# A hybrid decoder layer on eight cores: two projection items begun in the feed, two engines' loads, redrawn orders

### What is the reference?

```
xn   = rms_norm(x, norm_g)                       # (2048, 1024)
proj = xn @ w_in                                 # q k v g_attn b c h g_conv
q, k = partial_rope(q), partial_rope(k)          # 8 query heads, 2 key/value heads of 64
attn = softmax(q k^T / 8, window 128, a sink per head) @ v
y_attn = attn * silu(g_attn)
y_conv = b_gate * conv3(c_gate * h_in) * silu(g_conv)
h   = x + concat(y_attn, y_conv) @ w_out
out = rms_norm(h, final_g)
```

### What was edited?

The first two items behind the feed, G0 and G1, are divided by k. Their weights of k 0 and 1 (128 KB for each k, both items) are loaded by SyncE right behind the feed's own loads of that k, split by ScalarE and VectorE behind that k's split, and multiplied by `early(k)` behind `feed(k)`: six matmuls each. The weights of k 2 to 7 (192, 192 and 384 KB) are loaded by GpSimd in three transfers, once x of k 4 has landed; SyncE goes from the feed straight to the third item. G0 is split at column 640 in place of 512. The sums of squares are reduced ahead of `feed(7)`, `r` is spread within G0 and copied ahead of the copies of k, and the lists of the three engines behind the feed are put in another order. What is computed is the same.

The diff, cut to its core; further down, the lists of ScalarE and VectorE are interchanged in the same manner without other content:

```diff
+EARLY = 2
+EARLY_ITEMS = 2
+FIRST_PART = 5 * P
+ITEMS_AFTER = 4
...
+        def columns(j):
+            return EARLY * P if j < FEED + EARLY_ITEMS else 0
+        early_raw = w_raw[:, FEED:FEED + EARLY_ITEMS]
+        early_split = w_split[:, FEED // 2:FEED // 2 + EARLY_ITEMS]
+        def landed(j):
+            if j == FEED + 1:
+                return second_in, 16
+            return w_in_sbuf[j % RAW], 16 * ((j - FEED) // RAW + (0 if j % RAW in (FEED, FEED + 1) else 1))
...
-                if j == FEED:
-
-                    sp.dma_start(w_raw[:, slot, 0:HALF], w_items[j, :, 0:HALF]).then_inc(first_half_in, 16)
-                    sp.dma_start(w_raw[:, slot, HALF:], w_items[j, :, HALF:]).then_inc(w_in_sbuf[slot], 16)
-                else:
-                    sp.dma_start(w_raw[:, slot], w_items[j]).then_inc(w_in_sbuf[slot], 16)
...
+                if k < EARLY:
+                    sp.dma_start(early_raw[:, :, rows], w_items[FEED:FEED + EARLY_ITEMS, :, rows]
+                                 .rearrange("j p c -> p j c")).then_inc(early_in[k], 16)
             for j in range(FEED, N):
-                load_w(j)
+                if j >= FEED + EARLY_ITEMS:
+                    load_w(j)
...
+            pool.wait_ge(x_in[ITEMS_AFTER], 16)
+            c0 = columns(FEED)
+            pool.dma_start(early_raw[:, 0, c0:FIRST_PART], w_items[FEED, :, c0:FIRST_PART]).then_inc(first_half_in, 16)
+            pool.dma_start(early_raw[:, 0, FIRST_PART:], w_items[FEED, :, FIRST_PART:]).then_inc(first_rest_in, 16)
+            pool.dma_start(early_raw[:, 1, c0:], w_items[FEED + 1, :, c0:]).then_inc(second_in, 16)
...
+            def split_early(k):
+                rows = slice(k * P, (k + 1) * P)
+                act.wait_ge(early_in[k], 16)
+                act.activation(early_split[:, :, 0, rows], early_raw[:, :, rows], ACT.Copy).then_inc(early_hi, 1)
             def split_first():
-                j = FEED
+                c0 = columns(FEED)
                 act.wait_ge(first_half_in, 16)
-                act.activation(w_split[:, split_slot(j), 0, 0:HALF], w_raw[:, j % RAW, 0:HALF], ACT.Copy)\
+                act.activation(early_split[:, 0, 0, c0:FIRST_PART], early_raw[:, 0, c0:FIRST_PART], ACT.Copy)\
                     .then_inc(first_half_hi, 1)
-                act.wait_ge(w_in_sbuf[j % RAW], 16)
-                act.activation(w_split[:, split_slot(j), 0, HALF:], w_raw[:, j % RAW, HALF:], ACT.Copy)\
+                act.wait_ge(first_rest_in, 16)
+                act.activation(early_split[:, 0, 0, FIRST_PART:], early_raw[:, 0, FIRST_PART:], ACT.Copy)\
                     .then_inc(w_hi, 1)
             def split_w(j):
-                act.wait_ge(w_in_sbuf[j % RAW], 16 * ((j - FEED) // RAW + 1))
+                act.wait_ge(*landed(j))
                 if j - SPLIT >= FEED:
                     act.wait_ge(proj_done, proj_count(j - SPLIT))
                 elif split_slot(j) < FEED // 2:
                     act.wait_ge(fed, KT)
-                act.activation(w_split[:, split_slot(j), 0], w_raw[:, j % RAW], ACT.Copy).then_inc(w_hi, 1)
+                c0 = columns(j)
+                act.activation(w_split[:, split_slot(j), 0, c0:], w_raw[:, j % RAW, c0:], ACT.Copy).then_inc(w_hi, 1)
...
             start()
             split_feed(0)
+            split_early(0)
             split_feed(1)
+            split_early(1)
             split_feed(2)
             split_feed(3)
             square_x(0)
             split_first()
             split_w(G[1])
             split_w(H[0])
+            copy_r()
             copy_k(0)
             split_w(C[0])
-            copy_r()
             copy_k(1)
             copy_k(2)
+            tanh(G[0])
             copy_q(0)
             copy_q(1)
+            split_w(H[1])
             high_v(0)
-            split_w(H[1])
             high_v(1)
-            high_v(2)
             split_w(B[0])
             split_w(C[1])
             split_w(G[2])
-            tanh(G[0])
             split_w(H[2])
+            high_v(2)
             high_q(0, 0)
             high_q(0, 1)
+            first_tap(0)
             high_q(1, 0)
-            first_tap(0)
             high_q(1, 1)
+            high_k(0)
+            high_k(1)
             tanh(G[1])
             split_w(B[1])
...
+            def split_early(k):
+                rows = slice(k * P, (k + 1) * P)
+                dve.wait_ge(early_hi, k + 1)
+                dve.tensor_tensor(early_split[:, :, 1, rows], early_raw[:, :, rows],
+                                  early_split[:, :, 0, rows].bitcast(F32), ALU.subtract).then_inc(early_lo, 1)
...
             clear()
             split_feed(0)
+            split_early(0)
             split_feed(1)
+            split_early(1)
             split_feed(2)
             split_feed(3)
             split_feed(4)
             add_squares(3)
             fold_squares()
             split_feed(7)
+            mean_square()
             split_first()
-            mean_square()
             split_w(G[1])
             split_w(H[0])
+            negate_sinks()
+            scale_out(G[0])
             split_w(C[0])
-            scale_out(G[0])
             scale_out(G[1])
             copy_rope()
             rotate_k()
             rotate_q()
+            split_w(H[1])
+            split_w(B[0])
+            split_w(C[1])
+            scale_out(H[0])
+            split_w(G[2])
+            conv_input(C[0])
+            split_w(H[2])
             low_v(0)
...
             weigh(0, 2)
+            weigh(1, 3)
             add_means(1, 3)
-            weigh(1, 3)
...
+            def early(k):
+                for part, ready in enumerate((early_hi, early_lo)):
+                    pe.wait_ge(ready, k + 1)
+                    for j in range(FEED, FEED + EARLY_ITEMS):
+                        for w, v in PASSES[2 * part:2 + part]:
+                            pe.matmul(bank(j), w_split[:, split_slot(j), w, k * P:(k + 1) * P],
+                                      (x_hi, x_lo)[v][:, k, HALO:], start=k == 0 and w == 0 and v == 0, stop=False,
+                                      skip_group_check=True)
             def product(j, k0, k1):
-                if j == FEED and k0 == 0:
+                if j == FEED and k0 == EARLY:
                     pe.wait_ge(first_half_lo, 1)
-                elif k0 == 0 or j == FEED:
+                else:
                     pe.wait_ge(w_lo, j - FEED + 1)
-                if k0 == 0:
-                    if released(j):
-                        pe.wait_ge(*released(j))
+                if released(j):
+                    pe.wait_ge(*released(j))
                 n = SPAN[ITEMS[j][0]]
                 for k in range(k0, k1):
                     for i, (w, v) in enumerate(PASSES):
                         mm = pe.matmul(bank(j), w_split[:, split_slot(j), w, k * P:(k + 1) * P],
                                        (x_hi, x_lo)[v][:, k, W - n:],
-                                       start=k == 0 and i == 0, stop=k == KT - 1 and i == 2)
+                                       start=k == 0 and i == 0, stop=k == KT - 1 and i == 2,
+                                       skip_group_check=True)
                 if k1 == KT:
...
             warm_up()
             feed(0)
+            early(0)
             feed(1)
+            early(1)
             feed(2)
             feed(3)
             feed(4)
             feed(5)
             feed(6)
+            sums()
             feed(7)
-            sums()
-            product(G[0], 0, 4)
-            product(G[0], 4, 8)
+            product(G[0], 2, 5)
             spread_r()
-            product(G[1], 0, 8)
+            product(G[0], 5, 8)
+            product(G[1], 2, 8)
             turn_rope()
             product(H[0], 0, 8)
             product(C[0], 0, 8)
             turn_q(0)
             turn_q(1)
             product(H[1], 0, 8)
+            product(B[0], 0, 8)
             turn_k()
-            product(B[0], 0, 8)
             product(C[1], 0, 8)
             product(G[2], 0, 8)
             scores(0)
             product(H[2], 0, 8)
+            product(B[1], 0, 8)
             scores(1)
-            product(B[1], 0, 8)
             product(C[2], 0, 8)
+            scores(2)
             turn_p(0)
-            scores(2)
             product(G[3], 0, 8)
+            scores(3)
             product(H[3], 0, 8)
-            scores(3)
+            values(0)
             turn_p(1)
-            values(0)
             product(B[2], 0, 8)
             product(C[3], 0, 8)
+            turn_p(2)
             values(1)
-            turn_p(2)
             product(A[0], 0, 8)
             product(A[1], 0, 8)
             turn_p(3)
```

More of the change, by code:

```diff
@@ L99 @@
 TH = 4
-HALF = D_MODEL // 2
+EARLY = 2
+EARLY_ITEMS = 2
+FIRST_PART = 5 * P
+ITEMS_AFTER = 4
 STEPS_CONV = CONV_K
@@ L207, in hybrid_layer @@
         q_in = [sem(f"q_in{k}") for k in range(KT)]
+        early_in = [sem(f"early_in{k}") for k in range(EARLY)]
```

(149 more changed lines are left out.)

### What did one profiled run look like?

One profiled execution on the slowest core, in us unless ns is written; L12 is line 12 of the kernel. 1 busy time (PEld: TensorE's weight loads), 2 busy tenths in 40 slices (PEclk: granted clock), 3 DMA queues, 4 the chain that ended last, 5 costly groups with the idle time before them and its releaser, 6 DMA issues.

```text
span 127.5 us, 2757 instructions; the slowest of 8 cores (124.7 to 127.5 us)
## 1 busy us (share of the span) xinstructions
PE 118.1 (93%) x823; PEld 110.5 (87%) x823; DVE 96.1 (75%) x183; ACT 80.7 (63%) x173; POOL 19.6 (15%) x33
## 2 busy tenths in 40 slices
PE   4987999989899999999999999999999999999920
PEld 4975888878899999999999999999998988888910
DVE  1344778963789999879797989999789899980560
ACT  4145797734989969641988889995873455602440
POOL 3000000001140000204006122545660000000110
PEclk9999999999999999999999999999999999999998
DMA  3659979999999889993307856837410000000044
GB/s 74 158 126 305 313 189 250 146 310 372 318 341 329 260 314 320 308 321 81 154 0 186 307 166 188 285 99 239 144 41 3 3 0 0 0 0 5 0 165 167
DMA packets 13375, 22.27 MB, mean 175 GB/s; under 512 B 1552, under 2 KB 8880, under 8 KB 13360
## 3 DMA queue, kind: packets, MB, share of 16 engines
q1 hardware_dynamic: 13072, 21.89, 56.7%
q10 hardware_dynamic: 288, 0.20, 0.5%
HBM read 21.04 MB, written 1.05 MB: 173 GB/s over the span
## 4 chain that ended last, share of the span: by engine, by line
PE 69%; SPq 15%; DMA 7%; ACT 2%; issue 2%; DVE 1%; POOLq 0%; ACTq 0%; DVEq 0%
PE ps_proj L1173 43%; PE ps_s L1259 9%; DMA w_raw<-in_w_items 7%; SPq L350 6%; PE ps_t L1259 4%; SPq L353 4%; PE ps_s L1229 3%; SPq L351 3%; PE ps_o L1252 3%; PE ps_r L1259 2%; PE ps_o L1259 2%; PE ps_t L1240 1%; SPq L343 1%; SPq L344 1%; DVE w_split L729 1%
## 5 line engine op out<-in xcount | busy, mean ns | idle before, releaser
L1173 PE MATMUL ps_proj<-x_hi,w_split 128*128 128x256 f32 (+1 forms) x320 | 60.2, 284 | 0.5 <-DVE w_split L729 0.4
L1173 PEld LDWEIGHTS ps_proj<-x_hi,w_split 128*128 128x128 f32 x320 | 50.5, 190 | 1.1 <-issue 0.9
L1173 PE MATMUL ps_proj<-x_lo,w_split 128*128 128x256 f32 (+1 forms) x160 | 45.1, 282 | 0.0
L729 DVE TENSOR_TENSOR w_split<-w_raw,w_split 128x1024 fp32r<-128x1024 f32 x27 | 32.3, 1219 | 2.3 <-ACT w_split L463 1.9
L1173 PEld LDWEIGHTS ps_proj<-x_lo,w_split 128*128 128x128 f32 x160 | 30.4, 190 | 0.1
L463 ACT ACTIVATE w_split<-w_raw 128x1024 fp32r<-128x1024 f32 x27 | 27.5, 1055 | 2.1 <-DMA w_raw<-in_w_items 1.1
L1135 PE MATMUL ps_s<-w_split,x_hi 128*128 128x512 f32 x32 | 10.3, 404 | 1.5 <-ACT w_split L446 1.5
L716 DVE TENSOR_TENSOR w_split<-w_raw,w_split 128x512 fp32r<-128x512 f32 x8 | 5.5, 689 | 4.9 <-ACT w_split L446 4.8
L1259 PE MATMUL ps_s<-w_split,mix_hi 128*128 128x512 f32 x32 | 9.2, 393 | 0.0
L446 ACT ACTIVATE w_split<-w_raw 128x512 fp32r<-128x512 f32 x8 | 5.0, 627 | 6.5 <-DMA w_raw<-in_w_items 6.5
L400 POOL TENSOR_TENSOR x<-x,r_all 128x256 f32<-128x256 f32 x4 | 4.7, 1165 | 25.2 <-DVE x L834 25.2
(11 more groups left out here) (147 smaller groups left out, 211.9 us busy)
## 6 DMA issues: line engine op xcount, KB each, us to landing
w_raw<-in_w_items SPq DMA_DIRECT2D x27, 512.0 KB, 7.9
w_raw<-in_w_items SPq DMA_DIRECT2D x10, 256.0 KB, 7.5
x<-in_x_t SPq DMA_DIRECT2D x8, 192.0 KB, 7.1
w_raw<-in_w_items SPq DMA_DIRECT2D x8, 128.0 KB, 6.5
h<-in_x_own SPq DMA_DIRECT2D x1, 1024.0 KB, 9.9
x<-in_g_final SPq DMA_DIRECT2D x1, 512.0 KB, 6.2
out<-h SPq DMA_DIRECT2D x2, 256.0 KB, 2.4
out<-h SPq DMA_DIRECT2D x1, 320.0 KB, 2.6
```

The lines of the kernel that those rows point to most:

```text
L729: dve.tensor_tensor(w_split[:, split_slot(j), 1], w_raw[:, j % RAW], w_split[:, split_slot(j), 0].bitcast(F32), ALU.subtract).then_inc(w_l ...
L1173: mm = pe.matmul(bank(j), w_split[:, split_slot(j), w, k * P:(k + 1) * P], (x_hi, x_lo)[v][:, k, W - n:], start=k == 0 and i == 0, stop=k ...
```

### What were the times without the change?

| | |
|---|---|
| median of 2 runs | 128.19 us (127.54 to 128.85) |
| the profiled execution's own time | 129.05 us |
| its span, slowest core (all eight) | 127.5 us (124.7 to 127.5) |
| TensorE, matmuls | 118.1 us busy, 93% |
| TensorE, weight loads | 110.5 us, 87% |
| VectorE | 96.1 us, 75% |
| ScalarE | 80.7 us, 63% |
| GpSimd | 19.6 us, 15% |
| read from HBM, written | 21.04 MB, 1.05 MB |

### What was expected?

The prediction took TensorE to be bound by what lands in the first 37 us; 1.3 us of early gaps plus about 0.8 behind, less some 1.0 of new wait, gave 1.1 gained: 127.1 us, 125.8 to 128.7 in 8 of 10 cases.

### Did it help?

Change in run time: +2.2%.

| | before | after |
|---|---|---|
| median of all runs | 128.84 us (127.11 to 140.64, 10 runs) | 139.55 us (130.18 to 142.68, 12 runs) |
| ratio | | 1.0224, 95% interval 1.0138 to 1.0311 |
| span of the cores at full clock, profiled execution | 124.7 to 127.5 us | 125.4 to 129.4 us |

The account below looks back on a forecast made before the run.

Parts of the forecast that it names:

- the size of the new wait: At the last q of the feed: TensorE waits 0.3 to 2.2 us in place of 0.37, entered as some 1.0 us.
- the way to the other side: End of the feed: GpSimd's loads take their full share, last q at 29.5 us or later, VectorE late once; 129.3 us.
- The rival that the prediction priced at 129.3 us: Last q at 29.5 us or later, a redrawn order makes VectorE late once by a microsecond; no chance of its own given.
- the early products: Early feed: twelve matmuls of the two items fill about 1.5 us; 1.3 us of gaps filled or removed entered.
- the 256 KB for the early products: In the feed, ahead of k 2 to 7: a charge of 1.2 us at 217 GB/s.
- the orders: Behind engines that TensorE does not wait for: about zero, unless VectorE comes late for an earlier product.
- the bound: First 37 us: TensorE is bound by what lands; no gap behind that until the output products end.

### Why was the prediction wrong?

**The outcome and its main cause.** Forecast were 127.1 us and a gain of 1.1; measured was a ratio of 1.0224 (1.0138 to 1.0311), about 2.9 us lost. The main cause is that the 768 KB of the first two items, issued by GpSimd while SyncE's feed was still in flight, interleaved with it on the same 16 DMA engines and made the feed's last weights late: they were split at 28.3 us on average in place of 24.1. With these loads issued by SyncE behind the feed, and nothing else changed, they were split at 25.2 us, TensorE did not idle at all between 26.5 and 42 us on the four cores at full clock (1.48 us on average in the change), and the longest core at full clock took 126.1 to 126.6 us in each of four executions, where the change had 127.8 to 130.4 in every one. With 1 MB in GpSimd's queue and no early products the last weights were split at 28.7 us and the ratio was 1.041 (1.001 to 1.081); with the same kernel's loads in SyncE's queue it was 23.5 us and 1.004 (0.992 to 1.016). Issued by ScalarE in place of GpSimd at the same moment, the 768 KB cost the same: 28.5 us and 1.021 (1.015 to 1.027). What was not run is GpSimd's loads held back until the feed has landed; so these runs show the cost of loads that run beside the feed, and not that a second queue costs anything at another time.

The Trainium skill, DMA: Bandwidth & Descriptors, section "Issuing engines are not separate DMA queues", says that transfers started by different engines run on the same 16 DMA engines and interleave, and that starting them in parallel only saves sequencer time. The traces agree: between 18 and 29 us core 0 moved 2.57 MB with two queues and 2.66 MB with one.

**The step that failed: the size of the new wait.** The prediction saw this mechanism and named it as the way to the other side, but priced it too low. It set 768 KB at up to 2.3 us, by the 336 GB/s of the stage behind the feed, and entered a new wait of 1.0 us, somewhat under the middle of the 0.3 to 2.2 it gave (its own terms give 0.1 to 2.4). With that TensorE would have idled about 1.0 us between 26.5 and 42 us; it idled 2.39 us on the longest core, where the kernel before had 0.74, and 1.48 us on average over the cores, where that had 0.24. The bytes pass while the feed's small packets pass, where core 0 moved 234 GB/s. At that rate 0.79 MB take an estimated 3.4 us, and 3.1 us is what separates the change from the same kernel with SyncE's loads. The last weights of the feed were split at 27.0 to 29.6 us. The prediction had 29.5 as its upper bound, and a program that ends with its slowest core gets the upper bound, not the middle. The rival that the prediction priced at 129.3 us, the last weights at 29.5 us and VectorE late once, came nearest: they were split at 29.6 us on the longest core, and TensorE waited for VectorE's sum of squares on three cores (0.55, 0.80 and 2.30 us).

**A cost that was not in the sum: the clock.** Behind the wait TensorE was granted 0.50, its level of 1.2 GHz, for about 3 us on three of the six cores at full clock. From the last split to the turning of rope behind the two items these cores took 9.2 us, and two cores that kept the clock 7.7, so 1.5 us each. With ten matmuls of zeros in the wait, six of eight cores kept the full clock though the weights came just as late, and three of them took 7.7 us again; but the zeros cost the cores with a short wait as much, and the turning of rope came no earlier on average (37.5 us, beside 37.0). The Trainium skill, TensorE: Matmul & The Clock Gate, section "HAM oscillation — how this bites in real kernels", describes a wait for a DMA that lets the clock fall, so that the next work starts cold. The traces agree that it does, here behind waits of 1.84 and 1.55 us on two cores and three of 0.70 to 0.85 us on the third.

On average over the cores at full clock the terms add up: 0.2 us more idle time up to 26.5 us, 1.2 more behind it, and 1.5 us of half clock on half of the cores, together 2.2 us. The turning of rope came at 37.0 us, and at 34.8 before.

**A gain that did not come: the early products.** The prediction entered 1.3 us for gaps of the early feed filled or removed. On the longest core TensorE did idle 0.35 us between 4 and 26.5 us, where the longest before had 1.30, but that is the luck of one core: on average it was 1.29 us after and 1.06 before. What took the gain back are the 256 KB for the early products, which stand ahead of the rest of the feed. The prediction charged 1.2 us for that, and this was about right: measured are 1.3 to 1.7 us, the last split at 24.8 and 25.2 us in the two kernels with the early part and SyncE's loads against 23.5 without the early part. The twelve matmuls are worth an estimated 1.4 to 1.5 us, half of an item's 2.9 to 3.1, so they only paid for their own bytes: the turning of rope was at 34.5 us with them and at 34.4 without.

**Right with SyncE's loads, not in the change itself: the orders.** They were forecast as worth zero, and with SyncE issuing all loads they measured 1.004 (0.992 to 1.016), with 85.2 or 85.3 us of work behind the turning of rope, as before. But the prediction also held that they lie behind engines that TensorE does not wait for. With x late that is not so: on the second longest core of the change TensorE waited 2.30 us for VectorE's sum of squares, which now stands ahead of the feed's last step, and began the last q some 1.5 us later after its split than the other cores, an estimated 0.8 us of it for the new place of the sums. So a part of the loss there comes of the order and the late x together; the change with the sums put back and GpSimd's loads kept was not run. Putting the sums back has a price of its own: with SyncE's loads and the sums behind the feed, TensorE waited 0.92 us on all eight cores, since the mean on VectorE now comes ahead of the split of the first item.

**Right: the bound.** Ahead of 37 us the kernel was bound by what lands, and all of the difference arose ahead of 39 us.

### What carries over to other kernels?

A load is not free because another engine issues it. Here each byte put beside a stream that the critical engine waits for delayed that stream by about its time at the rate of that moment, so what is wanted later belongs behind it. Price such a collision in full, at the rate of the stage where it happens, and for the unluckiest core. A wait near 2 us on TensorE can cost more than itself, as the clock may fall behind it; look at the granted clock of the next few microseconds. And what is moved ahead of the last step of a feed must not hang on the last bytes of that feed.

### What did the runs show of the hardware that was not expected?

- Two queues with packets of very different size had like shares of the DMA engines while both were busy. Between 22 and 24 us on core 0 GpSimd's queue had 50.4% of their time with 46 packets (0.16 MB) and SyncE's 46.5% with 367 packets (0.23 MB). ScalarE's queue took 432 packets for the 0.79 MB for which GpSimd's took 208, with the same effect on the last weights.
- The half clock came behind 1.84 us of idle time with 0.55 us shortly before it on core 0, behind 1.55 us on core 6, and behind 0.80, 0.85 and 0.70 us within some 4 us on core 7, but not on core 5, which had 1.46 us and 2.30 us some 5 us apart. What decides between them these runs do not show.
